# Per-token inverse roots in the norms, taken on 128x4 numbers and spread by unit-matrix products

## The chip, the core and the metric

The kernel runs on one core of one Trainium2 chip. The metric is the device time of one execution in microseconds (us). The kernel before was timed three times, and its median stands for it. One more execution was taken with the hardware profiler on; the stretches and rows below come from that one.

## What is computed

A two-layer trunk over 512 tokens of width 1024, in float32. Before each of its four sub-layers, and once at the end, it takes an RMS norm over the 1024 features of a token; the first four are followed by a shift and a scale per feature, the last one by a gain per feature:

```
def rms_norm(x, gain=None):
    y = xf * lax.rsqrt(jnp.mean(xf * xf, axis=-1, keepdims=True) + RMS_EPS)
    if gain is not None:
        y = y * gain
...
for layer in range(2):
    h = modulate(rms_norm(x), sh_m, sc_m)
    x = x + g_m * (dsa_mixer(h) if layer == 0 else gated_deltanet_mixer(h))
    h = modulate(rms_norm(x), sh_f, sc_f)
    x = x + g_f * peer_ffn(h)
return rms_norm(x, final_norm)
```

## The kernel before

The stream x lies in SBUF as `xT`, transposed: 8 blocks of 128 features on the partitions, 512 tokens along the free dimension. So a norm's sum runs over partitions, and the inverse root belongs to a column. Five norms are run, called norm0 to norm4. norm0 stands ahead of the attention, norm1 ahead of the first PEER stage, norm2 ahead of the gated DeltaNet, norm3 ahead of the second PEER stage, norm4 at the end.

Every engine has its own program, written out in order, and the programs meet at semaphores only. A norm is spread over the engines like this:

- **ScalarE** (ACT, `norm`, L1689) squares the 8 blocks of `xT` into `hT`, 128x512 numbers each (L1696).
- **TensorE** (PE) sums over the partitions, with a 128x128 matrix of ones as the stationary operand and a block of squares as the moving one, all into PSUM bank 2: every partition then holds the same 512 sums. A float32 product is issued as two passes. norm0, norm2 and norm4 sum 8 blocks (`add_square`, L511 to L518, 16 passes of 512 columns). In norm1 and norm3 GpSimd (POOL, L1645) adds the squares of blocks 0 to 6 into `hT[0]`, and PE sums that and block 7 (`norm_added`, L490, L494 and L496).
- ACT takes the square root of the 128x512 sums into `rstd` and frees bank 2 with it (L1698).
- **VectorE** (DVE, `norm`, L2218) takes the reciprocal of the 128x512 roots (L2221) and multiplies the 8 blocks by it (L2230).
- ACT applies scale and shift to each block (L1712) and rounds it to the high half of a float32r pair (L1707); DVE subtracts to get the low half (L2225). DVE's order is two products ahead, then by turns one low half and one product. PE starts the next stage's first tile block by block as these halves come (L539 in the attention, L839 in the DeltaNet, L736 to L738 with the transpose L723 in PEER). In norm4 ACT multiplies by the gain instead (L1715), and SP stores the output two blocks at a time (L1447).

What stands next to the norms in the engines' programs:

- In norm0, PE goes on to the modulations (L501): `ada_rows(0)` to `(3)` (L476, 16 passes each, stationary operands of 32 columns) into banks 2, 4, 2, 4, and between them `ada_columns` (L486, four one-column products with `ada_part` as the stationary operand, so 8 passes each). ACT copies each row group out of its bank (L1729), then splits the first two input weights (L1679, POOL L1471 takes their low halves). DVE adds the bias (L2210), and only then does ACT apply scale and shift.
- In norm1, PE goes on to `late_rows` (L695; L701, four groups of 16 passes, into banks 3, 4, 5 and 2, in that order), and then to the first PEER tile. `late_columns` (L711, 32 one-column passes) comes after the second tile.
- In norm1 and norm3, ACT splits two PEER weight tiles behind the root (`first_splits`, L1840), and POOL takes their low halves (L1512, two tiles).
- In norm2, ACT's squares are mixed with two weight splits (L1969).

`take(b)` makes PE wait until a bank is free, `full(b)` makes a reader wait until it is filled, and `marks` carries the counts from PE's program to the others'.

Of the kernel before, what the change touches and what calls it, by code (L numbers as in the profile page):

```python
# [12 lines left out]
ACT = mybir.ActivationFunctionType  # L13
# [3 lines left out]
P = 128  # L17
T = 512
TT = T // P
D = 1024  # L20
KD = D // P
# [122 lines left out]
def hybrid_trunk(nc, x_t, c_t, ada_w, ada_b, a_w_in, a_kv_norm, a_w_uk, a_w_uv, a_w_out, b_w_in, b_conv,  # L144
# [4 lines left out]
    def sem(name):  # L149
        if name not in sems:  # L150
            sems[name] = ctx.enter_context(nc.semaphore(name))
        return sems[name]

    def sb(name, shape, dt=F32, where=None):
        return (where or ctx).enter_context(nc.sbuf_tensor(name, shape, dt))
# [4 lines left out]
    with ctx:  # L160
        bank = [ctx.enter_context(nc.psum_tensor(f"bank{b}", [P, T], F32)) for b in range(8)]
        psum_full = [sem(f"psum_full{b}") for b in range(8)]
        psum_free = [sem(f"psum_free{b}") for b in range(8)]


        xT = sb("xT", [P, KD, T])
        hT = sb("hT", [P, KD, T])
        rstd = sb("rstd", [P, T])
        mods = sb("mods", [P, 2, 6 * KD])
        ident = sb("ident", [P, P])  # L170
        stacked = sb("stacked", [P, NARROW])
        ones = sb("ones", [P, P])
        eps = sb("eps", [P, 1])
        fnorm = sb("fnorm", [P, KD])
# [250 lines left out]
        marks = {}  # L425
# [3 lines left out]
        def _(pe):  # L429
            t = Tally(pe)  # L430

            def mark(stage):

                marks[stage] = {k: v for k, v in t.n.items() if isinstance(k, int) or k.startswith("split")}

            def take(b):

                pe.wait_ge(psum_free[b], t.turn(b))
# [42 lines left out]
            def ada_columns(n):  # L481
# [5 lines left out]
                                          ones[:, 0:1], start=True, stop=True)  # L487
                return mm

            def norm_added(stage, times):  # L490

                take(2)
                pe.wait_ge(sem("squares_added"), (KD - 2) * times)
                nc.tensor.matmul(bank[2][:, :], ones[:, :], hT[:, 0, :], start=True, stop=False)  # L494
                pe.wait_ge(sem("squares"), t.turn("squares", KD) + KD)
                nc.tensor.matmul(bank[2][:, :], ones[:, :], hT[:, KD - 1, :], start=False, stop=True  # L496
                                 ).then_inc(psum_full[2], 1)
                mark(stage)
                marks[stage][2] -= 1

            def modulations():  # L501
                mark("mod")
# [5 lines left out]
                        ada_columns(n - 1)  # L508
                ada_columns(3).then_inc(psum_full[3], 1)

            def add_square(k):  # L511

                if k == 0:
                    take(2)
                pe.wait_ge(sem("squares"), t.turn("squares") + 1)
                mm = nc.tensor.matmul(bank[2][:, :], ones[:, :], hT[:, k, :], start=(k == 0), stop=(k == KD - 1))
                if k == KD - 1:
                    mm.then_inc(psum_full[2], 1)  # L518

            def norm(stage):  # L520
                for k in range(KD):
                    add_square(k)
                mark(stage)
                marks[stage][2] -= 1

            def attention():
                mark("attn")
# [1129 lines left out]
        def _(act):  # L1657
            t = Tally(act)
# [27 lines left out]
                in_high(1)  # L1686
                act.wait_ge(sem("mods_ready"), 1)

            def norm(stage, gain=None, l=0, sh=0, sc=0, split=None, x_block=None, prelude=None, ahead=None):  # L1689
                sync(stage)  # L1690
                for k in range(KD):
                    if ahead:
                        ahead(k)
                    if x_block:
                        act.wait_ge(*x_block(k))
                    nc.scalar.activation(hT[:, k, :], xT[:, k, :], ACT.Square).then_inc(sem("squares"), 1)  # L1696
                full(2)
                nc.scalar.activation(rstd[:, :], bank[2][:, :], ACT.Sqrt, scale=1.0 / D, bias=eps[:, 0:1]  # L1698
                                     ).then_inc(psum_free[2], 1)
                if stage == "norm0":  # L1700
                    modulations()
                high = prelude() if prelude else None

                def high_of_input(k):

                    act.wait_ge(sem("act_step"), t.turn("act_step") + 1)
                    nc.scalar.activation(split[:, 0, k, :], hT[:, k, :], ACT.Copy).then_inc(sem("hx_high"), 1)  # L1707

                for k in range(KD):
                    act.wait_ge(sem("hn_ready"), t.turn("hn") + 1)  # L1710
                    if gain is None:
                        ins = nc.scalar.activation(hT[:, k, :], hT[:, k, :], ACT.Identity,  # L1712
                                                   bias=mods[:, l, sh + k:sh + k + 1], scale=mods[:, l, sc + k:sc + k + 1])
                    else:
                        ins = nc.scalar.activation(hT[:, k, :], hT[:, k, :], ACT.Copy, scale=gain[:, k:k + 1])  # L1715
                    if split is not None:
                        ins.then_inc(sem("act_step"), 1)
                        if k > 0:
                            high_of_input(k - 1)
                    else:  # L1720
                        ins.then_inc(sem("h_ready"), 1)
                if split is not None:
                    high_of_input(KD - 1)
                    act.sem_inc(sem("h_ready"), KD)
                return high
# [453 lines left out]
                 x_block=lambda k: (psum_free[k % 2], marks["norm3"][k % 2] - (KD // 2 - 1 - k // 2)),  # L2179
                 prelude=lambda: first_splits(1))  # L2180
            peer(1, high)
            act.wait_ge(sem("small_loaded"), 48)
            norm("norm4", gain=fnorm, x_block=lambda k: (psum_free[k], marks["norm4"][k]))


        @block.vector
        def _(dve):
# [5 lines left out]
            def full(b):  # L2193
                dve.wait_ge(psum_full[b], t.turn(b) + 1)

            def step(ins):

                ins.then_inc(sem("dve_step"), 1)
                dve.wait_ge(sem("dve_step"), t.turn("dve_step") + 1)
# [18 lines left out]
            def norm(stage, nth=None, to=None, between=None):  # L2218
                sync(stage)
                dve.wait_ge(psum_free[2], t.turn(2) + 1)  # L2220
                step(nc.vector.reciprocal(rstd[:, :], rstd[:, :]))  # L2221

                def low_of_input(k):
                    dve.wait_ge(sem("hx_high"), KD * nth + k + 1)
                    nc.vector.tensor_tensor(to[:, 1, k, :], hT[:, k, :], to[:, 0, k, :].bitcast(F32), ALU.subtract  # L2225
                                            ).then_inc(sem("hx_ready"), 1)

                behind = KD if between else 2
                for k in range(KD):
                    nc.vector.tensor_tensor(hT[:, k, :], xT[:, k, :], rstd[:, :], ALU.mult).then_inc(sem("hn_ready"), 1)  # L2230
                    if to is not None and k >= behind:
                        low_of_input(k - behind)
                if between:
                    between()
                if to is not None:
                    for k in range(KD - behind, KD):
                        low_of_input(k)

            def attention():
                sync("attn")  # L2240
# [640 lines left out]
```

## Time and profile before

| | us |
|---|---|
| median of 3 runs | 3599.19 |
| lowest and highest run | 3589.68, 3601.59 |
| the profiled execution, its own time | 3586.02 |
| span of the profiled execution | 3584.2 |
| PE busy | 3463.3 (97%) |
| DVE busy | 2604.0 (73%) |
| ACT busy | 1767.7 (49%) |
| POOL busy | 1120.5 (31%) |

In the rows further down, an instruction stands with its line in the kernel, its operation, and what it writes and reads ("out<-in"). Times are us from the span's start. A timeline row gives start, duration (of all, where several are merged: "x16"), engine, line, operation, and in brackets how long the engine sat idle before it and what released it. A row of a single line gives minimum, median and maximum duration in ns. The matmul durations include the way through the array, so passes that follow one another begin closer together than they last. PEclk is the clock granted to TensorE as a share of 2.4 GHz: 1.00 is 2.4 GHz and 0.50 is 1.2 GHz.

### The profile page before, as it was taken

To read this page: it belongs to the slowest core of one execution; us is meant where nothing else is said; L and a number is where in the kernel's file an instruction comes from. 1 tells how busy PE (TensorE), PEld (TensorE's weight loads), DVE (VectorE), ACT (ScalarE), POOL (GpSimd) and SP (SyncE) were. 2 spreads that over 40 slices of the span, in tenths; PEclk is the share of its full clock that TensorE was granted. 3 is DMA by queue.
4 is the path that set the end of the run, shared out by engine and by line. 5 is a ranking of instruction groups with operands and counts; after the bars stand their busy time and mean duration, and the time that the engine had idled before them with its cause. 6 is when DMAs were issued, how large, how long until landed. Compare 5 with 4: busy or idle time off the path is not lost.

```text
span 3584.2 us, 62733 instructions
## 1 busy us (share of the span) xinstructions
PE 3463.3 (97%) x19978; PEld 3144.9 (88%) x19978; DVE 2604.0 (73%) x4761; ACT 1767.7 (49%) x3216; POOL 1120.5 (31%) x852
## 2 busy tenths in 40 slices
PE   7988999999999999998999999899999999999998
PEld 5545799999999999997776688689999999999997
DVE  2654668579996888886887644585669996888886
ACT  3354445557884333335774133345557875333333
POOL 2100442434441222222664002343444442222221
PEclk8999999999999999999999999999999999999999
DMA  7654245799999999993457452235698999999995
GB/s 241 210 166 141 73 140 172 235 331 333 381 377 370 359 345 350 344 345 105 156 172 209 131 161 78 80 114 174 198 342 302 375 376 365 368 348 347 345 349 192
DMA packets 519774, 914.08 MB, mean 255 GB/s; under 512 B 70256, under 2 KB 359152, under 8 KB 511216
## 3 DMA queue, kind: packets, MB, share of 16 engines
q1 hardware_dynamic: 445936, 644.23, 52.4%
q0 software_dynamic: 73728, 268.47, 21.0%
q8 instruction: 59, 0.97, 0.1%
q14 instruction: 51, 0.42, 0.0%
HBM read 782.54 MB, written 130.02 MB: 255 GB/s over the span
## 4 chain that ended last, share of the span: by engine, by line
PE 87%; ACT 5%; DMA 3%; DVE 3%; issue 1%; SPq 0%; POOL 0%; DVEq 0%; ACTq 0%; POOLq 0%
PE bank L736 11%; PE bank L738 11%; PE bank L737 11%; PE bank L808 10%; PE bank L810 10%; PE bank L809 10%; PE bank L784 5%; PE bank L446 3%; PE bank L956 2%; PE bank L965 1%; PE bank L539 1%; PE bank L747 1%; DMA w_ring<-b_w_in 1%; PE bank L1030 1%; PE bank L1032 1%
## 5 line engine op out<-in xcount | busy, mean ns | idle before, releaser
L736 PE MATMUL bank<-hx,hl 128*128 128x384 f32 (+1 forms) x2304 | 798.0, 346 | 0.8 <-POOL hl L1512 0.8
L738 PE MATMUL bank<-hx,hl 128*128 128x384 f32 (+1 forms) x2304 | 785.7, 341 | 0.0
L737 PE MATMUL bank<-hx,hl 128*128 128x384 f32 (+1 forms) x2304 | 785.5, 341 | 0.0
L808 PE MATMUL bank<-W,hl 128*128 128x384 f32 x2048 | 688.8, 336 | 6.2 <-DVE W L2558 6.2
L810 PE MATMUL bank<-W,hl 128*128 128x384 f32 x2048 | 688.4, 336 | 0.0
L809 PE MATMUL bank<-W,hl 128*128 128x384 f32 x2048 | 688.3, 336 | 0.0
L1535 POOL DMA_INDIRECT rows<-p_v,erow x256 | 262.0, 1024 | 850.8 <-DVE xtok L2565 828.8
L1535 POOL DMA_INDIRECT rows<-p_u,erow x256 | 356.6, 1393 | 405.1 <-DVE rows L2491 367.2
L1840 ACT ACTIVATE hl<-hT 128x1024 fp32r<-128x1024 f32 x272 | 287.8, 1058 | 358.1 <-PE bank L810 303.4
L1840 ACT ACTIVATE hl<-w_ring 128x1024 fp32r<-128x1024 f32 x272 | 287.6, 1058 | 342.7 <-PE bank L810 304.7
L736 PEld LDWEIGHTS bank<-hx,hl 128*128 128x128 f32 x2304 | 434.6, 189 | 10.5 <-POOL hl L1512 1.0
L738 PEld LDWEIGHTS bank<-hx,hl 128*128 128x128 f32 x2304 | 433.3, 188 | 10.5
L737 PEld LDWEIGHTS bank<-hx,hl 128*128 128x128 f32 x2304 | 434.0, 188 | 8.6
L2400 DVE TENSOR_TENSOR hl<-w_ring,hl 128x1024 fp32r<-128x1024 f32 x220 | 269.5, 1225 | 193.2 <-ACT hl L1840 144.9
L808 PEld LDWEIGHTS bank<-W,hl 128*128 128x128 f32 x2048 | 385.4, 188 | 7.0 <-DVE hl L2400 5.5
L809 PEld LDWEIGHTS bank<-W,hl 128*128 128x128 f32 x2048 | 385.4, 188 | 0.0
L810 PEld LDWEIGHTS bank<-W,hl 128*128 128x128 f32 x2048 | 385.2, 188 | 0.0
L2400 DVE TENSOR_TENSOR hl<-hT,hl 128x1024 fp32r<-128x1024 f32 x220 | 269.5, 1225 | 117.7 <-ACT hl L1840 73.6
L2565 DVE SCALAR_TENSOR_TENSOR xtok<-rows,gtok,xtok 128x1024 f32<-128x1024 f32 x256 | 327.3, 1279 | 0.0
L2491 DVE SCALAR_TENSOR_TENSOR rows<-rows,xtok 128x1024 f32<-128x1024 f32 x256 | 303.5, 1218 | 1.1 <-DMA rows<-p_u,erow 1.1
L1907 ACT ACTIVATE oh<-oh,gT 128x128 f32<-128x128 f32 x768 | 235.6, 389 | 93.4 <-DVE oh L2520 93.4
L1874 ACT ACTIVATE hT<-bank 128x384 f32<-128x384 f32 x256 | 123.6, 483 | 263.3 <-PE bank L738 262.8
(355 smaller groups left out, 5411.0 us busy)
## 6 DMA issues: line engine op xcount, KB each, us to landing
w_ring<-p_u_t SPq DMA_DIRECT2D x128, 512.0 KB
hT<-p_u_t SPq DMA_DIRECT2D x128, 512.0 KB
w_ring<-p_v SPq DMA_DIRECT2D x128, 512.0 KB
hT<-p_v SPq DMA_DIRECT2D x128, 512.0 KB
act_scratch<-hT SPq DMA_DIRECT2D x256, 192.0 KB
g_scratch<-gst SPq DMA_DIRECT2D x48, 1024.0 KB
gg<-g_scratch SPq DMA_DIRECT2D x64, 768.0 KB
ua<-act_scratch SPq DMA_DIRECT2D x256, 192.0 KB
```

The costliest lines, as they stand in the source:

```text
L736: nc.tensor.matmul(bank[s][:, c:], hi, hx[:, 0, k, c:], start=(k == 0), stop=False)
L737: nc.tensor.matmul(bank[s][:, c:], hi, hx[:, 1, k, c:], start=False, stop=False)
L738: mm = nc.tensor.matmul(bank[s][:, c:], lo, hx[:, 0, k, c:], start=False, stop=(k == KD - 1))
L808: nc.tensor.matmul(bank[j][:, P:], hi, W[:, s, 0, :], start=first, stop=False)
L809: nc.tensor.matmul(bank[j][:, P:], hi, W[:, s, 1, :], start=False, stop=False)
L810: mm = nc.tensor.matmul(bank[j][:, P:], lo, W[:, s, 0, :], start=False, stop=last)
L1535: nc.gpsimd.indirect_dma_start(rows[:, r, :], None, table, bass.IndirectOffsetOnAxis(ap=erow[:, j:j + 1], axis=0)).then_inc(sem(f"row_load ...
L1840: nc.scalar.activation(hl[:, s, 0, :, :], raw(s), ACT.Copy).then_inc(sem(f"high_done{s}"), 1)
L1907: ins = nc.scalar.activation(oh[:, a, 1, j, :], oh[:, a, 1, j, :], ACT.Copy, scale=gT[:, ds(first + j, 1)])
L2400: nc.vector.tensor_tensor(hl[:, s, 1, :, :], raw(s), hl[:, s, 0, :, :].bitcast(F32), ALU.subtract).then_inc(sem(f"split_done{s}"), 1)
L2491: nc.vector.scalar_tensor_tensor(rows[:, r, :], rows[:, r, :], 1.0, xtok[:, :], ALU.mult, ALU.mult, accum_out=out).then_inc(sem("row_used" ...
L2565: nc.vector.scalar_tensor_tensor(xtok[:, :], rows[:, r, :], column, xtok[:, :], ALU.mult, ALU.add).then_inc(sem("row_used"), 1)
```

## The change

The square roots and reciprocals are taken once per token, on 128x4 numbers (token within a group of 128 on the partitions, four groups), and no longer on 128 equal copies. For this:

- PE's sums turn round (`sums`): the squares are the stationary operand, in four slices of 128 tokens, and one column of ones is the moving one. Each block costs four one-column products in place of one of 512 columns.
- ACT takes the root of 128x4 sums into the new tile `root`, and DVE its reciprocal.
- PE spreads the result (`spread`): for each of the four groups one product of the `root` column, broadcast over 128 columns, with the unit matrix, 128 columns wide, into bank 2. PE waits there for DVE's reciprocal.
- DVE's 8 products read the spread numbers out of bank 2, and DVE frees the bank behind the eighth product.
- norm4: DVE multiplies by gain and inverse root in one instruction per block, and ACT's products with the gain go.

```
+        root = sb("root", [P, TT])
...
+            def sums(k, first, last):
+                for q in range(TT):
+                    mm = nc.tensor.matmul(bank[2][:, q:q + 1], hT[:, k, q * P:(q + 1) * P], ones[:, 0:1],
+                                          start=(first and q == 0), stop=(last and q == TT - 1))
+                if last:
+                    mm.then_inc(psum_full[2], 1)
+
+            def spread(stage):
+                pe.wait_ge(sem("root_ready"), int(stage[-1]) + 1)
+                take(2)
+                for q in range(TT):
+                    mm = nc.tensor.matmul(bank[2][:, q * P:(q + 1) * P], root[:, q:q + 1].to_broadcast([P, P]), ident[:, :],
+                                          start=True, stop=True)
+                mm.then_inc(psum_full[2], 1)
+                mark(stage)
+                marks[stage][2] -= 2
+
             def norm_added(stage, times):
                 take(2)
                 pe.wait_ge(sem("squares_added"), (KD - 2) * times)
-                nc.tensor.matmul(bank[2][:, :], ones[:, :], hT[:, 0, :], start=True, stop=False)
+                sums(0, True, False)
                 pe.wait_ge(sem("squares"), t.turn("squares", KD) + KD)
-                nc.tensor.matmul(bank[2][:, :], ones[:, :], hT[:, KD - 1, :], start=False, stop=True
-                                 ).then_inc(psum_full[2], 1)
-                mark(stage)
-                marks[stage][2] -= 1
+                sums(KD - 1, False, True)
+                spread(stage)
...
             def norm(stage):
+                take(2)
                 for k in range(KD):
-                    add_square(k)
-                mark(stage)
-                marks[stage][2] -= 1
+                    pe.wait_ge(sem("squares"), t.turn("squares") + 1)
+                    sums(k, k == 0, k == KD - 1)
+                spread(stage)
...
                 full(2)
-                nc.scalar.activation(rstd[:, :], bank[2][:, :], ACT.Sqrt, scale=1.0 / D, bias=eps[:, 0:1]
+                nc.scalar.activation(root[:, :], bank[2][:, 0:TT], ACT.Sqrt, scale=1.0 / D, bias=eps[:, 0:1]
                                      ).then_inc(psum_free[2], 1)
+                t.turn(2)
...
-                for k in range(KD):
+                for k in range(KD if split is not None else 0):
                     act.wait_ge(sem("hn_ready"), t.turn("hn") + 1)
...
-                        ins = nc.scalar.activation(hT[:, k, :], hT[:, k, :], ACT.Copy, scale=gain[:, k:k + 1])
...
                 dve.wait_ge(psum_free[2], t.turn(2) + 1)
-                step(nc.vector.reciprocal(rstd[:, :], rstd[:, :]))
+                nc.vector.reciprocal(root[:, :], root[:, :]).then_inc(sem("root_ready"), 1)
+                full(2)
+                if to is None:
+                    for k in range(KD):
+                        nc.vector.scalar_tensor_tensor(hT[:, k, :], xT[:, k, :], fnorm[:, k:k + 1], bank[2][:, :],
+                                                       ALU.mult, ALU.mult).then_inc(sem("h_ready"), 1)
+                    return
...
                 for k in range(KD):
-                    nc.vector.tensor_tensor(hT[:, k, :], xT[:, k, :], rstd[:, :], ALU.mult).then_inc(sem("hn_ready"), 1)
-                    if to is not None and k >= behind:
+                    nc.vector.tensor_tensor(hT[:, k, :], xT[:, k, :], bank[2][:, :], ALU.mult).then_inc(sem("hn_ready"), 1)
+                    if k >= behind:
                         low_of_input(k - behind)
+                dve.wait_ge(sem("hn_ready"), KD * (nth + 1))
+                dve.sem_inc(psum_free[2], 1)
                 if between:
                     between()
```

## Rows read from the trace of the kernel before

**Rows 1.** The page: the chain that ended last, by engine.

```profile
PE 87%; ACT 5%; DMA 3%; DVE 3%; issue 1%; SPq 0%; POOL 0%; DVEq 0%; ACTq 0%; POOLq 0%
```

**Rows 2.** Single lines: the root, the reciprocal and the products of all five norms.

```profile
L1698 ACT ACTIVATE rstd<-bank,eps x5: 687/687/687, 20.3 to 3570.7; 128x512 f32<-128x512 f32 x5
...
L2221 DVE RECIPROCAL rstd<-rstd x5: 3352/3353/3354, 21.1 to 3571.4; 128x512 f32<-128x512 f32 x5
...
L2230 DVE TENSOR_TENSOR hT<-xT,rstd x40: 676/684/2875, 24.5 to 3579.0; 128x512 f32<-128x512 f32 x40
```

**Rows 3.** Timeline of norm4.

```profile
3561.36 5.36 DVE L2586 SCALAR_TENSOR_TENSOR xT<-bank,mods,xT 128x512 f32<-128x512 f32 x8 [9.83 <-PE bank L823]
...
3563.48 7.13 PE L516 MATMUL bank<-hT,ones 128*128 128x512 f32 x16 [1.40 <-ACT hT L1696]
...
3574.76 4.90 DVE L2230 TENSOR_TENSOR hT<-xT,rstd 128x512 f32<-128x512 f32 x8
3575.49 5.01 ACT L1715 ACTIVATE hT<-hT,fnorm 128x512 f32<-128x512 f32 x8 [4.15 <-DVE hT L2230]
```

**Rows 4.** Timeline of norm2.

```profile
1653.20 7.13 PE L516 MATMUL bank<-hT,ones 128*128 128x512 f32 x16 [1.40 <-ACT hT L1696]
...
1664.48 1.90 DVE L2230 TENSOR_TENSOR hT<-xT,rstd 128x512 f32<-128x512 f32 x3
```

**Rows 5.** Timeline of norm0 and the modulations behind it.

```profile
11.80 8.50 PE L516 MATMUL bank<-hT,ones 128*128 128x512 f32 x16 [11.80 <-ACT hT L1696]
...
21.17 3.64 PE L476 MATMUL bank<-ada_ring,cond 128*32 128x512 f32 x32 [0.87 <-ACT rstd L1698]
...
33.00 3.64 PE L476 MATMUL bank<-kT,cond 128*32 128x512 f32 x16 [0.72 <-DMA kT<-ada_w]
...
36.57 3.57 PE L486 MATMUL bank<-ones,ada_part 128*128 128x1 f32 x16
```

**Rows 6.** Timeline of norm1: POOL's and DVE's work, the end of PEER's first tile.

```profile
366.86 4.72 POOL L1512 TENSOR_TENSOR hl<-w_ring,hl 128x1024 fp32r<-128x1024 f32 x2 [0.87 <-ACT hl L1840]
...
369.25 4.08 DVE L2230 TENSOR_TENSOR hT<-xT,rstd 128x512 f32<-128x512 f32 x3
...
380.85 0.69 DVE L2225 TENSOR_TENSOR hx<-hT,hx 128x512 fp32r<-128x512 f32 x1
...
384.50 0.40 PE L738 MATMUL bank<-hx,hl 128*128 128x512 f32 x1
```

**Rows 7.** Timeline of norm3: the products and the first low half.

```profile
2281.58 4.00 DVE L2230 TENSOR_TENSOR hT<-xT,rstd 128x512 f32<-128x512 f32 x3
...
2286.48 0.69 DVE L2225 TENSOR_TENSOR hx<-hT,hx 128x512 fp32r<-128x512 f32 x1 [0.90 <-ACT hx L1707]
```

**Rows 8.** PE's timeline around the 32 one-column passes behind PEER's second tile.

```profile
389.96 0.39 PE L738 MATMUL bank<-hx,hl 128*128 128x512 f32 x1
390.19 3.80 PE L711 MATMUL bank<-ones,rows 128*128 128x1 f32 x32
393.85 2.06 PE L747 MATMUL bank<-keys,qm 128*128 128x128 f32 x8
```

**Rows 9.** PE in stretches of 1 us: stretch, length, busy (count), PEclk, DMA share, GB/s.

```profile
36.00:37.00 1.00, 1.00 (x6) 0.50 1.05 377
...
394.00:395.00 1.00, 1.00 (x5) 0.50 0.00 0
```

**Rows 10.** Nearest forms: broadcast product, root and reciprocal of 128x4, products from PSUM and SBUF.

```profile
1697.36 1.05 PE L873 MATMUL bank<-tri,gsel 128*128 128x128 f32 x8
...
L2119 ACT ACTIVATE ssq<-ssq,eps x16: 284/287/310, 2062.4 to 2185.7; 128x4 f32<-128x4 f32 x16
...
L2742 DVE RECIPROCAL ssq<-ssq x16: 161/171/172, 2064.6 to 2189.4; 128x4 f32<-128x4 f32 x16
...
L2660 DVE TENSOR_TENSOR amat<-amat,BS x16: 691/1328/1675, 1717.7 to 1931.7; 128x512 f32<-128x512 f32 x16
...
L2663 DVE TENSOR_TENSOR pack<-bank,eDT x16: 675/678/684, 1718.3 to 1933.3; 128x512 f32<-128x512 f32 x16
```

More of the change, by code:

```diff
@@ L509, in modulations @@
                 ada_columns(3).then_inc(psum_full[3], 1)
[L511 to L518, printed above, removed]
             def norm(stage):
+                take(2)
                 for k in range(KD):
-                    add_square(k)
-                mark(stage)
-                marks[stage][2] -= 1
+                    pe.wait_ge(sem("squares"), t.turn("squares") + 1)
+                    sums(k, k == 0, k == KD - 1)
+                spread(stage)
             def attention():
@@ L1687, in modulations, with norm @@
                 act.wait_ge(sem("mods_ready"), 1)
-            def norm(stage, gain=None, l=0, sh=0, sc=0, split=None, x_block=None, prelude=None, ahead=None):
+            def norm(stage, l=0, sh=0, sc=0, split=None, x_block=None, prelude=None, ahead=None):
                 sync(stage)
@@ L1707, in high_of_input @@
                     nc.scalar.activation(split[:, 0, k, :], hT[:, k, :], ACT.Copy).then_inc(sem("hx_high"), 1)
-                for k in range(KD):
+                for k in range(KD if split is not None else 0):
                     act.wait_ge(sem("hn_ready"), t.turn("hn") + 1)
[L1711 to L1714, printed above, removed]
-                        ins = nc.scalar.activation(hT[:, k, :], hT[:, k, :], ACT.Copy, scale=gain[:, k:k + 1])
[L1716 to L1721, printed above, removed]
+                    ins = nc.scalar.activation(hT[:, k, :], hT[:, k, :], ACT.Identity,
+                                               bias=mods[:, l, sh + k:sh + k + 1], scale=mods[:, l, sc + k:sc + k + 1])
+                    ins.then_inc(sem("act_step"), 1)
+                    if k > 0:
+                        high_of_input(k - 1)
                 if split is not None:
@@ L2181, in _ @@
             peer(1, high)
-            act.wait_ge(sem("small_loaded"), 48)
-            norm("norm4", gain=fnorm, x_block=lambda k: (psum_free[k], marks["norm4"][k]))
+            norm("norm4", x_block=lambda k: (psum_free[k], marks["norm4"][k]))
         @block.vector
@@ L2229, in norm @@
                 for k in range(KD):
-                    nc.vector.tensor_tensor(hT[:, k, :], xT[:, k, :], rstd[:, :], ALU.mult).then_inc(sem("hn_ready"), 1)
-                    if to is not None and k >= behind:
+                    nc.vector.tensor_tensor(hT[:, k, :], xT[:, k, :], bank[2][:, :], ALU.mult).then_inc(sem("hn_ready"), 1)
+                    if k >= behind:
                         low_of_input(k - behind)
+                dve.wait_ge(sem("hn_ready"), KD * (nth + 1))
+                dve.sem_inc(psum_free[2], 1)
                 if between:
                     between()
-                if to is not None:
-                    for k in range(KD - behind, KD):
-                        low_of_input(k)
+                for k in range(KD - behind, KD):
+                    low_of_input(k)
             def attention():
```

## The prediction

> **What bounds the kernel now.** I read the page's chain first: TensorE (PE) carries 87% of what ended last, ACT 5%, DVE 3% [rows 1]. A norm costs time only where PE stands still, so next come the single lines: each norm takes one root of 687 ns and one reciprocal of 3353 ns, one behind the other, on 128x512 numbers [rows 2]. Then the timelines of the five norms, since each has other work around it. In norm4 and norm2 PE's sums follow one another without a break, 7.13 us for 16 passes of 512 columns, and the products start 11.28 us after the sums' start in both (3574.76 less 3563.48, 1664.48 less 1653.20) [rows 3, 4]. In norm0 what follows is not the products but the modulations, whose last columns end at 40.1 [rows 5]. In norm1 and norm3 the first three products take 4.08 and 4.00 us, in norm2 1.90 [rows 4, 6, 7]: one reaches 2875 ns against a median of 684 [rows 2], while POOL takes low halves [rows 6].
>
> **The sums.** 8 blocks times 4 slices times 2 passes make 64 one-column passes for 16 wide ones. The nearest rows have this very form. Behind PEER's second tile 32 of them took 3.80 us, 0.12 us each [rows 8]; in the modulations 16 took 3.57 us, 0.22 each [rows 5], and there the granted clock was 0.50, so 1.2 GHz [rows 9]. Which of 64 x 0.12 = 7.7 and 64 x 0.22 = 14.1 us it is decides this case. In rows 8 the last wide product started at 389.96; PE then ran nothing but one-column passes until 394.0, and from 394 on the clock was 0.50 [rows 8, 9]. In rows 5 it was low through the one-column passes from 36.57 to 40.1, with PE busy all the while [rows 9]. I conclude that such passes neither hold the clock nor lift it, and give norm4 and norm2 the same fall. Their stage's wide products had ended when DVE's first update started at 3561.36 [rows 3], 2.1 us ahead of the sums; in rows 8 the clock was gone 3.6 us behind the last wide product. That leaves 1.5 us, 12 passes, at 0.12, and 52 at 0.22: 1.4 + 11.4 = 12.8 us for 7.13, so +5.7 in each.
>
> The Trainium skill ("TensorE: Matmul & The Clock Gate", "LDWEIGHTS (loading the stationary operand)") counts a weight load by its columns alone, 128 / 1.2 = 107 ns, whatever the clock; by that the 64 passes would take 6.8 us at either level, as an estimate, and the result would be the one of the first rival. The trace differs: 0.12 and 0.22 us.
>
> **Root, reciprocal, spread.** From sums to products the chain now holds root and reciprocal, 11.28 - 7.13 = 4.15 us with their gaps. After: a root of 128x4, 0.29; a reciprocal of 128x4, 0.17 [rows 10]; 8 passes of 128 columns, 1.05 us at full clock [rows 10] and 2.06 at half [rows 8]; some 0.3 for the hand-overs. So 1.8 or 2.8 us: a gain of 1.4 (half clock) to 2.3.
>
> **The products** read bank 2. A product with one PSUM operand lasts 678 ns [rows 10], as long as now, but eight in a row come every 0.67 us (5.36 / 8) for 0.61 (4.90 / 8) [rows 3]: +0.4 over a norm. DVE's new wait, for its own eighth product, has only the last low halves and norm0's small additions behind it, and that product is at most one instruction old: nothing. SP's and POOL's queues keep their order.
>
> Norm by norm, on PE's path:
>
> norm4: +5.7 - 1.4 = +4.3 to the first product. Two blocks are then ready 1.4 us later, where with ACT's gain products it takes about 2.0 (0.73 to ACT's first, two of 0.63) [rows 3]: -0.6. The stores behind it are the same. **+3.7.**
>
> norm2: +5.7 - 1.4 + 0.4. **+4.7.**
>
> norm3: only blocks 0 and 7 are summed, 16 one-column passes (1.9 us) for 4 wide ones, half of them ahead of the last square: nothing. Root to product gains 1.4 to 2.3. And the first products need not stand behind POOL: amid POOL's work in the DeltaNet, products from PSUM never left 675 to 684 ns, while those from two SBUF tiles reached 1675 [rows 10]. Late next is DVE's first low half, again from two SBUF tiles. POOL holds it until about 2283.5 (its end in norm1 is 2.3 us behind the first product's start [rows 6], so 2283.9 here [rows 7], less 0.4 for the shorter root). It started at 2286.48 [rows 7], so it and all behind it come some 3 us earlier, and a little more as DVE is ahead of ACT. **-3.4**; bounds -4 and -1 (PSUM products held too).
>
> norm1: the same for DVE, but two new waits in PE's queue. `late_rows` is queued behind `spread`'s wait for the reciprocal, and its fourth group takes bank 2, which DVE frees only behind its eighth product and the low half of block 5. That half ends at 381.5 now [rows 6], so at 378.5. PEER's first tile is queued behind that group: 16 passes, 1.8 us at full clock (3.64 / 2 [rows 5]), then the 8 blocks of the tile, no longer beside DVE's and ACT's halves but after them, some 0.85 us each (three passes and a transpose): 387.1. PE idles ahead of the fourth group, so I add 1.4 us for a clock that starts low, as in norm0 (16 passes of sums in 8.50 us for 7.13 [rows 3, 5]). 388.5 for 384.9 [rows 6]: **+3.6**, bounds +2 and +6.5 (half clock throughout).
>
> norm0: the root is hidden now, behind modulations that wait for a load until 33.0 [rows 5]. That cover holds only since `ada_rows(0)` can start at 21.17, once ACT has read bank 2. After the change the bank is free behind DVE's eighth product. The sums start at 11.80 with the clock low (8.50 us now for 7.13 [rows 3, 5]), and by the argument above nothing lifts it: 14.1 us, to 25.9. With 2.8 to the products and 8 x 0.67 the bank is free at 34.1. Then PE has two row groups in a row, 3.64 us each at half clock [rows 5]. They are 512 columns wide, so I let them lift the clock as the sums do now, after 2.8 us (1.4 lost at half speed): 12 passes, and the other 20 at 0.114 (3.64 / 32 [rows 5]), to 39.2. The rest at full clock: two groups of 1.82, four column groups of 8 x 0.12, and 0.6 for an evacuation that PE waits for. That ends at 47.3 for 40.1. **+7.2**, bounds 0 (full clock from the start) and +16 (half throughout).
>
> Sum: 3.7 + 4.7 - 3.4 + 3.6 + 7.2 = **+16 us**. Nothing behind absorbs it: SP's loads of the attention and of PEER wait for the same tiles and move along. The profiled execution took 3586.0, so 3602 for its like. It lies 13.2 us under the median of the runs, 3599.2, to which I add the 16: **3615 us**, 0.4% slower. About 0.3%, 11 us, is what a measurement of this kernel can tell from no change.
>
> **Rivals.** First: a PE that is never idle keeps the full clock through one-column passes. Then 64 of them take 7.7 us, +0.6, and the chain behind gains 2.3: norm2 -1.3, norm4 -2.3, norm3 -3.4, norm1 +2; norm0 nothing, since `ada_rows(0)` starts near 28 and the load of 33.0 hides it. Sum -5: 3594, within 0.3%, so not slower. It decides at the 394.0 of rows 8, where the clock was gone after 3.8 us of such passes; that speaks against it, and for it only that one fall is one row. The Trainium skill ("TensorE: Matmul & The Clock Gate", Part 1) has the gate follow how busy the engine has been; read plainly, that is this rival. The trace speaks against that reading.
>
> Second: the row groups of 32 stationary columns don't lift the clock in norm0. For it: the group at 33.0 ran its whole 3.64 us at half clock. Against: it stood alone, and here two follow each other. Price: +16 for +7.2, so 3624.
>
> Third: PSUM products stand behind POOL as well. Then norm3 gains 1 for 3.4, and norm1's halves come 2.4 later: 3620. Rows 10 speak against it.
>
> **How the numbers follow.** Forecast 0.60, first rival 0.16, second 0.16, third 0.08. The forecast's own bounds (norm0 +5 to +12, norm1 +2 to +6.5) and the 12 us over which three runs spread put a quarter of it within 0.3%. A quarter of the first rival is faster by more than that, the rest the same; of the other two nearly all is slower. That makes 0.04, 0.25 and 0.71. The range takes in the second and third and the upper part of the first: 3597 to 3631.
>
> **What would show it.** In the changed profile the sums of norm2 and norm4 last near 12.8 us, in passes of 0.12 and then 0.22, PEclk falling to 0.50 within them; `ada_rows(0)` starts near 34 and the last column ends near 47; norm1's fourth row group waits for DVE, and the first tile ends near 388.5; in norm3 the first products last 0.68, and the first low half starts 3 us sooner. Sums of 7.7 us in norm2 and norm4 would make the forecast wrong, and so would modulations of norm0 that end before 43.

## The result and the profile after

The change makes the kernel a little slower. 14 runs of each gave a median of 3607.01 us (3597.91 to 3621.17) for the changed kernel beside 3596.90 (3582.50 to 3607.92) for the one before. The ratio is 1.0029, with a 95% interval of 1.0015 to 1.0043: +10.4 us, from +5.4 to +15.5 (the medians lie 10.1 apart). That is just at the 0.3% below which the prediction counted a difference as no change; the interval leaves no room for a gain. The profiled execution of the changed kernel took 3605.43 us, its span 3603.3.

The spans of the two profiled executions lie 19.1 us apart. About half of that, 10.1 us, lies in the second PEER stage, which no edit touches: from norm3's first PEER transpose to DVE's first update ahead of norm4 it took 1273.9 us before and 1284.0 after. In a second execution of the changed kernel it took 1272.3, and in one of the kernel before with another order in norm1 alone 1284.3. The first PEER stage scatters as much: from DVE's first update behind the first attention to its first update ahead of norm2, two executions of the kernel before took 1328.8 and 1338.8 us. Read the five norms, then, and not the span.

In the page of the changed kernel the chain by engine, which answers to [rows 1], has moved from PE to DVE:

```profile
PE 82%; DVE 7%; ACT 5%; DMA 3%; issue 2%; SPq 0%; DVEq 0%; POOL 0%; ACTq 0%
```

Timeline of norm0 in the changed kernel, which answers to [rows 5]: L495 are the sums, L506 the spread, L477 and L487 the modulations' rows and columns, L551 the attention's first tile.

```profile
12.55 13.78 PE L495 MATMUL bank<-ones,hT 128*128 128x1 f32 x64 [12.55 <-ACT hT L1708]
...
26.98 2.08 PE L506 MATMUL bank<-ident,root 128*128 128x128 f32 x8 [0.64 <-DVE root L2227]
29.09 4.87 DVE L2242 TENSOR_TENSOR hT<-xT,bank 128x512 f32<-128x512 f32 x8 [2.17 <-PE bank L506]
34.17 5.32 PE L477 MATMUL bank<-ada_ring,cond 128*32 128x512 f32 x32 [5.11 <-DVEq L2246]
...
45.09 1.95 PE L487 MATMUL bank<-ones,ada_part 128*128 128x1 f32 x16
...
46.85 4.65 POOL L1483 TENSOR_TENSOR iw<-w_ring,iw 128x1024 fp32r<-128x1024 f32 x2 [44.08 <-ACT iw L1691]
...
47.28 1.94 DVE L2221 TENSOR_SCALAR mods<-mods 128x8 f32<-128x8 f32 x1
...
52.19 0.77 PE L551 MATMUL bank<-hxa,iw 128*128 128x512 f32 x1 [5.16 <-DVE hxa L2237]
```

The 64 passes take 13.78 us, 0.215 each: the pace that norm4's have further down at a listed clock of 0.50. (For the first 47 us the list has 1.00 throughout, also where row groups of one form start at the one speed and end at the other; there the durations are the better witness.) PE then stands for 5.11 us until DVE has freed bank 2. From the first sums to the first attention tile it is 39.64 us; before it was 31.89, from the 11.80 of [rows 5] to this row:

```profile
43.69 0.77 PE L539 MATMUL bank<-hxa,iw 128*128 128x512 f32 x1 [3.54 <-DVE hxa L2225]
```

Timeline of norm1, which answers to [rows 6]: L713 are the late row groups, L750 the first PEER tile, L723 the late columns behind the second tile.

```profile
369.15 0.26 ACT L1710 ACTIVATE root<-bank,eps 128x4 f32<-128x4 f32 x1
...
370.44 4.68 POOL L1524 TENSOR_TENSOR hl<-w_ring,hl 128x1024 fp32r<-128x1024 f32 x2 [0.18 <-ACT hl L1847]
371.69 3.64 PE L713 MATMUL bank<-vA,cond 128*32 128x512 f32 x16
371.80 1.88 DVE L2242 TENSOR_TENSOR hT<-xT,bank 128x512 f32<-128x512 f32 x3 [2.17 <-PE bank L506]
...
381.86 3.23 PE L713 MATMUL bank<-prob,cond 128*32 128x512 f32 x16 [2.95 <-DVEq L2246]
...
391.60 0.40 PE L750 MATMUL bank<-hx,hl 128*128 128x512 f32 x1
...
397.29 3.63 PE L723 MATMUL bank<-ones,rows 128*128 128x1 f32 x32
```

Three products now end in 1.88 us, although POOL is at work (4.08 in [rows 6]). The fourth row group waits 2.95 us for DVE. From the root to the late columns it is 28.14 us; before it was 25.05, from this root to the 390.19 of [rows 8]:

```profile
365.14 0.69 ACT L1698 ACTIVATE rstd<-bank,eps 128x512 f32<-128x512 f32 x1 [1.34 <-PE bank L496]
```

norm2 and norm4 (which answer to [rows 4] and [rows 3]), and norm3's first products and first low half ([rows 7]):

```profile
1661.87 10.31 PE L495 MATMUL bank<-ones,hT 128*128 128x1 f32 x64 [1.40 <-ACT hT L1708]
...
1674.85 1.89 DVE L2242 TENSOR_TENSOR hT<-xT,bank 128x512 f32<-128x512 f32 x3 [2.17 <-PE bank L506]
...
2285.26 0.94 PE L495 MATMUL bank<-ones,hT 128*128 128x1 f32 x8
...
2289.74 1.88 DVE L2242 TENSOR_TENSOR hT<-xT,bank 128x512 f32<-128x512 f32 x3 [1.25 <-PE bank L506]
...
2292.54 1.98 DVE L2237 TENSOR_TENSOR hx<-hT,hx 128x512 fp32r<-128x512 f32 x1 [0.91 <-ACT hx L1720]
...
2294.78 0.45 PE L735 MATMUL bank<-ident,hT 128*128 128x128 f32 x1 [5.08 <-DVE hx L2237]
...
3580.89 10.97 PE L495 MATMUL bank<-ones,hT 128*128 128x1 f32 x64 [1.40 <-ACT hT L1708]
...
3594.54 5.36 DVE L2231 SCALAR_TENSOR_TENSOR hT<-xT,fnorm,bank 128x512 f32<-128x512 f32 x8 [2.17 <-PE bank L506]
```

The start of norm3's sums and its first PEER transpose before:

```profile
2274.64 1.02 PE L494 MATMUL bank<-hT,ones 128*128 128x512 f32 x2
...
2287.43 0.45 PE L723 MATMUL bank<-ident,hT 128*128 128x128 f32 x1 [9.99 <-DVE hx L2225]
```

Stretches of norm4 after, in the profile that has its sums at 3580.89 (length, then PE, PEld, DVE, ACT and POOL with counts, PEclk, DMA share, GB/s):

```profile
3582.00:3584.00 2.00, 2.00 (x20) 2.00 (x19) 2.00 (x4) 1.91 (x4) 0.00 (x0) 1.00 0.00 0
3584.00:3586.00 2.00, 2.00 (x12) 2.00 (x11) 0.13 (x1) 1.96 (x3) 0.00 (x0) 0.51 0.00 0
```

PE is busy all through both, with nothing but one-column passes. The granted clock falls from 1.00 to 0.50 between them, and passes that began 0.11 us apart begin 0.21 apart (the counts, 20 and 12, take in those that a stretch cuts). The wide products had ended before DVE's update started at 3578.77.

The same five stretches in us, in the two profiled executions above first, then in those of the experiments below that have the same code there:

| norm, stretch | old form | new form | predicted | measured (means) |
|---|---|---|---|---|
| norm0, first sums to first attention tile | 31.89, 30.13, 31.58, 30.47 | 39.64, 39.74, 40.00, 39.85, 40.85 | +7.2, to the last columns | +9.0 |
| norm1, root to late columns | 25.05, 25.02 | 28.14, 28.14, 28.03, 28.06, 27.80 | +3.6 | +3.0 |
| norm2, sums to first product | 11.28 in four | 12.98, 12.92, 15.93, 14.72 | +4.7, with the products | +2.9 |
| norm3, sums to first PEER transpose | 12.79, 12.79, 12.80 | 9.52 in seven | -3.4 | -3.3 |
| norm4, sums to first product | 11.28 in four | 13.65, 15.43, 15.48, 14.72 | +4.3 | +3.5 |
| norm4, first product to the end (one step for two) | 9.43 to 9.44 in three | 8.76 to 8.78 in seven | -0.6 | -0.7 |

They add up to +14.4 us. In the two profiled executions alone norm0 gives 7.8, norm1 3.1, norm2 1.7, norm3 -3.3 and norm4 1.7 (2.4 less 0.7): +11.0. Both lie inside the measured +5.4 to +15.5.

### The profile page after: what moved, and what is told of

The parts are those of the page before. It is cut to its first block, busy times and chain, and to the rows that moved or that the text cites. A ratio compares the mean times of both kernels' runs of the same rounds, so it can differ in the third digit from the quotient of the medians.

```text
span 3603.3 us, 63130 instructions
## 1 busy us (share of the span) xinstructions
PE 3491.0 (97%) x20186; PEld 3187.2 (88%) x20186; DVE 2588.6 (72%) x4761; ACT 1760.6 (49%) x3208; POOL 1125.9 (31%) x852
## 4 chain that ended last, share of the span: by engine, by line
PE 82%; DVE 7%; ACT 5%; DMA 3%; issue 2%; SPq 0%; DVEq 0%; POOL 0%; ACTq 0%
PE bank L748 10%; PE bank L750 10%; PE bank L749 10%; PE bank L820 10%; PE bank L821 10%; PE bank L822 10%; PE bank L796 5%; PE bank L968 2%; PE bank L977 1%; DVE prod L2719 1%; PE bank L495 1%; DVE oh L2533 1%; PE bank L551 1%; PE bank L759 1%; PE bank L1042 1%
## 5 line engine op out<-in xcount | busy, mean ns | idle before, releaser
L750 PE MATMUL bank<-hx,hl 128*128 128x384 f32 (+1 forms) x2304 | 785.4, 341 | 0.0
L750 PEld LDWEIGHTS bank<-hx,hl 128*128 128x128 f32 x2304 | 433.1, 188 | 10.4
```

What stands on the lines that cost most here:

```text
L750: mm = nc.tensor.matmul(bank[s][:, c:], lo, hx[:, 0, k, c:], start=False, stop=(k == KD - 1))
```

## The experiments

**Both kernels once more,** with no edit, to see what repeats.

> The kernel before once more, unchanged, for the scatter of its stages. Theory: the 10 us by which the second PEER stage (from the loads behind norm3 to the first update of x ahead of norm4) was longer in the profile of the changed kernel is scatter between executions, so this run's stage differs by several us from the 1264.8 us of the first profile (2296.6 to 3561.4), while its norms repeat to 0.1 us: 11.28 us from sums to products in norm2 and norm4. Rival: the stage repeats within 1 us at 1264.8, and the 10 us belong to the change.

> The changed kernel once more, unchanged. Theory: norm2 and norm4 need 10.3 to 12.8 us for the sums, by where in them the clock falls, and 13 to 15 us to the first product; the first attention tile starts 39.6 us after the first sums start (52.19 less 12.55), within 1 us; the second PEER stage differs from 1274.9 us (2303.9 to 3578.8) by several us. Rival: that stage repeats within 1 us, so that 10 us of it are the change's.

They took 3592.45 and 3598.52 us. The kernel before repeats norm1 to norm4 to a few hundredths of a us, and norm0, with its waits for loads, to 1.8; its second PEER stage repeats to 1.2 us, not the several that were expected. In the changed kernel that stage differs by 11.7 us between two executions, so the 10 us of the first aren't the change's. Its norm0 to norm3 repeat to 0.1. Its norm4 doesn't: the sums took 12.74 us, not 10.97. Sums and stretches of norm4 in the second execution of the changed kernel:

```profile
3572.20 12.74 PE L495 MATMUL bank<-ones,hT 128*128 128x1 f32 x64 [1.40 <-ACT hT L1708]
```

```profile
3572.00:3574.00 2.00, 1.80 (x14) 1.80 (x14) 2.00 (x4) 1.92 (x4) 0.00 (x0) 0.85 0.03 8
3574.00:3576.00 2.00, 2.00 (x11) 2.00 (x11) 1.44 (x3) 1.91 (x4) 0.00 (x0) 0.50 0.00 0
```

The program is the same. With 0.85 as the mean of 2 us at 1.00 and 0.50, the clock fell some 1.2 us into the sums here; in the first execution it was 3 us. So this term has a spread of its own: the eight such sums in four executions that have norm2 and norm4 as the change has them took 10.31, 10.97, 10.24, 12.74, 13.25, 12.80, 12.04 and 12.04 us, a mean of 11.80, and the fall came 0.6 to 4.0 us into them.

**Another bank for norm0's spread,** so that `ada_rows(0)` needn't wait for DVE.

```
+        def spread_bank(stage):
+            return 5 if stage == "norm0" else 2
```

(and `bank[spread_bank(stage)]` for `bank[2]` wherever the spread is written, read and freed)

> The changed kernel with one edit: in norm0 the inverse roots are spread into bank 5, so that bank 2 is free again once ACT has read the sums. Theory (the held bank is norm0's cost): ada_rows(0) starts right behind the spread, near 29.2 in place of 34.17 (both less the scatter of the first load), the modulations' last column ends 5 us sooner, near 42, and so does the start of the first attention tile, near 47. Rival (the 64 one-column passes at half clock are the cost, and the modulations would wait for their load anyway): the first attention tile starts within 1 us of 52.2.

Timeline of its norm0 (L480 rows, L490 columns, L556 the first attention tile):

```profile
28.79 4.16 PE L480 MATMUL bank<-ada_ring,cond 128*32 128x512 f32 x32
...
38.56 1.95 PE L490 MATMUL bank<-ones,ada_part 128*128 128x1 f32 x16
...
45.67 0.76 PE L556 MATMUL bank<-hxa,iw 128*128 128x512 f32 x1 [5.16 <-DVE hxa L2243]
```

The rows start as soon as the spread is done, and from the first sums (12.36) to the first attention tile it is 33.31 us, 6.7 less than the new form's mean of 40.0. So 6.7 of norm0's 9.0 us are the wait for bank 2 and what follows from it, as far as one execution shows. The other 2.3 I put down to the slower sums, less what the waits for loads hide of them; that is argued and not measured by itself.

The whole execution took 3598.14 us, 0.4 less than the changed kernel beside it. Of the 6 us, 4.5 were still there at the end of the first attention (its last product at 360.95 for 365.40), and the stages behind gave them back; one execution can't say more, since those stages differ by as much between two executions of one kernel.

**Wide products between the sums,** to hold the clock in norm2 and norm4: behind blocks 1, 3 and 5.

```
                 for k in range(KD):
                     pe.wait_ge(sem("squares"), t.turn("squares") + 1)
                     sums(k, k == 0, k == KD - 1)
+                    if stage != "norm0" and k in (1, 3, 5):
+                        pe.wait_ge(psum_free[1], t.now(1))
+                        nc.tensor.matmul(bank[1][:, :], ones[:, :], hT[:, k, :], start=True, stop=True)
```

> The changed kernel with three wide products of float32 (512 columns, two passes each, 2.6 us in all) put in between the sums of norm2 and norm4, behind blocks 1, 3 and 5, into bank 1, where nobody reads them. Theory (the sums lose by the clock, which falls while only one-column passes run): PEclk stays at 1.00 through the sums, all 64 one-column passes come every 0.11 to 0.12 us, sums and added products together take 9.8 to 10.3 us in spite of the 2.6 us added (10.3 and 11.0 before), the spread 1.05 in place of 2.08, and the first product comes 11.5 to 12.2 us after the sums' start. Rival (the passes cost by their number, whatever the clock): the sums take 2.6 us longer, 12.9 and 13.6 us, and the first product comes at 15.6 and 16.3 us.

The remedy did harm. PE's timeline of its norm2 (L538 are the added products), and stretches of the same time:

```profile
1667.85 2.53 PE L495 MATMUL bank<-ones,hT 128*128 128x1 f32 x16 [1.40 <-ACT hT L1711]
1670.24 2.05 PE L538 MATMUL bank<-hT,ones 128*128 128x512 f32 x2
```

```profile
1668.00:1670.00 2.00, 2.00 (x15) 2.00 (x16) 2.00 (x4) 1.97 (x4) 1.23 (x1) 0.76 0.03 8
1670.00:1672.00 2.00, 2.00 (x4) 1.06 (x5) 1.09 (x2) 2.00 (x5) 1.86 (x1) 0.50 0.00 0
...
1680.00:1684.00 4.00, 4.00 (x14) 2.97 (x14) 0.00 (x0) 0.00 (x0) 0.00 (x0) 0.50 0.00 0
```

The clock was gone before the first wide product started, and three of them didn't bring it back. Each pair of wide passes then held PE for 1.85 us from its start to the next pass's, 0.89 being the price at full clock (7.13 / 8 [rows 3]). The sums lasted 17.9 us (1667.85 to 1685.74), and the execution 3614.77, beside 3598.52 for the changed kernel.

**A wide product behind every block but the last,** from the first block on, since in the run above the first one came too late.

```
-                    if stage != "norm0" and k in (1, 3, 5):
+                    if stage != "norm0" and k < KD - 1:
```

> The changed kernel with a wide product (128x512 ones by a block of squares, two passes, result unused) behind the one-column passes of each of the first seven blocks, in norm2 and norm4; three of them, behind every second block, left the clock at 0.50. Theory: it is the wide columns that count, and from the first block on there are enough of them, as in the kernel before, where wide sums with the same idle time ahead held 1.00. Then PEclk stays 1.00 through the sums, which with the added products last 64 x 0.11 + 7 x 0.89 = 13.3 us in both norms. Rival: one-column passes of a block are enough to bring the clock down, whatever stands between them: PEclk 0.50 from 2 to 4 us behind the sums' start, and 24 to 28 us for the sums (64 x 0.215 + 7 x 2.05 = 28.1 at half speed throughout).

The rival came true. Stretches of its norm4, whose sums start at 3598.28:

```profile
3598.00:3600.00 2.00, 1.72 (x10) 1.32 (x11) 2.00 (x4) 1.92 (x4) 0.00 (x0) 0.89 0.03 8
3600.00:3602.00 2.00, 2.00 (x9) 1.49 (x7) 1.52 (x3) 1.92 (x4) 0.00 (x0) 0.50 0.00 0
...
3602.00:3622.00 20.00, 20.00 (x59) 13.80 (x59) 0.00 (x0) 1.47 (x2) 0.00 (x0) 0.50 0.00 0
```

The clock falls some 1.3 us into the sums (0.89 as the mean of the first 2 us), just behind the start of the first wide product at 3599.20, and stays at 0.50 for the 22 us up to 3622, although PE is busy in all of them and more than half of the time (1.85 of each 3.4 us) goes into 512-column passes. The last sums end at 3622.91, 24.6 us after the first, and the execution took 3636.44 us, beside 3584.88 for the kernel before. The kernel before, with the same 1.40 us of idle time ahead of its sums and wide passes alone, held 1.00 from 3570 to 3577 in its second execution. So here the fall comes with the one-column passes, and wide ones between them neither prevented nor undid it. What does it, their one column or the load of a new operand ahead of each, these runs don't tell; nor was it tried to put wide products ahead of the first sums.

**DVE's eight products first in norm1,** in the changed kernel.

```
-                behind = KD if between else 2
+                behind = KD if between or stage == "norm1" else 2
```

> The changed kernel, with DVE's eight products of norm1 put ahead of all its low halves. Theory: the fourth row group of norm1 stands behind DVE's eighth product, because it needs bank 2 (2.95 and 2.84 us of idle time ended by DVE in the two looks at the changed kernel). With the products first, eight times 0.61 us, bank 2 is free some 5 us after the first product, before the third row group has ended, and the fourth follows it with under 0.5 us of idle time: from the last product of the last attention head to the late columns 28.2 to 28.8 us, for 31.3 in the changed kernel and 29.6 in the kernel before. Rival: the first PEER tile is really set by ACT's high and DVE's low halves, which the reordering only delays; then the idle time moves behind the fourth group, with DVE or ACT as its releaser, and the stretch stays within 1 us of 31.3.

Timeline of its norm1, which answers to that of the changed kernel above:

```profile
372.63 0.27 ACT L1710 ACTIVATE root<-bank,eps 128x4 f32<-128x4 f32 x1
...
375.17 2.38 PE L713 MATMUL bank<-vA,cond 128*32 128x512 f32 x16
375.28 4.87 DVE L2242 TENSOR_TENSOR hT<-xT,bank 128x512 f32<-128x512 f32 x8 [2.17 <-PE bank L506]
377.38 3.61 PE L713 MATMUL bank<-probT,cond 128*32 128x512 f32 x32
...
380.81 1.89 PE L713 MATMUL bank<-prob,cond 128*32 128x512 f32 x16
...
394.59 3.63 PE L723 MATMUL bank<-ones,rows 128*128 128x1 f32 x32
```

The wait is gone, and so is more than the wait. From the last attention product (369.47) to the late columns it is 25.1 us, below the 28.2 to 28.8 of the theory; from the root 21.96, for 28.14 in the changed kernel and 25.0 in the one before. Most of the surplus over the 2.95 us of the wait is the clock, in two parts. In the changed kernel it fell again 0.5 us behind PE's pause, and the fourth group took 3.23 us (PEclk 0.59 in 382 to 384, 0.56 in 384 to 386). Here PE never pauses, PEclk is 1.00 from 377 to 385, and that group takes 1.89. The other part isn't shown to come from the order: the first three groups took 1.4 us less, since the clock rose sooner, 3.5 us behind the root for 6.4. PE does the same work up to there in both kernels, and in the five executions with norm1 as the change has it the first group took 1.92 to 3.64 us. So up to 1.4 of the 6.2 us may be luck.

The execution took 3598.05 us, beside a median of 3592.64 for the kernel before; a single one can't show a gain of this size in the whole.

**The new form only where it gains:** norm1, with the products first, and norm3; old sums, root and reciprocal in norm0, norm2 and norm4, with norm4's one step kept.

```
-                    sums(k, k == 0, k == KD - 1)
-                spread(stage)
+                    mm = nc.tensor.matmul(bank[2][:, :], ones[:, :], hT[:, k, :], start=(k == 0), stop=(k == KD - 1))
+                mm.then_inc(psum_full[2], 1)
...
+                spread = stage in ("norm1", "norm3")
+                by = bank[2] if spread else rstd
```

> The new form only where POOL has added the squares before (norm1, with products first, and norm3); the old wide sums, root and inverse in norm0, norm2 and norm4, with norm4's last two steps still as one. Theory (each norm's cost is its own and adds up): first sums to first attention tile back to 30 to 32 us (39.6 in the changed kernel), norm2 sums to first product 11.3 (13.0), norm4 11.3 (13.6) and its end 0.6 sooner than before for the missing ACT products; norm1 1.0 to 1.3 better than before, norm3 3.3 better. In all 5 us below the kernel before, a ratio of 0.9986 (0.997 to 1.000), and 15 below the changed kernel. Rival (what a norm gains is given back in the stage behind it, which waits for loads): every norm's stretch comes out as above, but the ratio is not below 0.9995.

It beats the kernel before, and so the changed one too, which is the slower of the two: 3583.91 us (12 runs) beside 3592.64 for the kernel before (17 runs), a ratio of 0.9971 (0.9953 to 0.9989), so -10.4 us, between -16.9 and -4.0. The rival falls with the upper end. Timeline rows at the start and the end of the stretch of norm0, norm1 and norm3:

```profile
12.14 9.03 PE L535 MATMUL bank<-hT,ones 128*128 128x512 f32 x16 [12.14 <-ACT hT L1710]
...
42.61 0.77 PE L553 MATMUL bank<-hxa,iw 128*128 128x512 f32 x1 [3.51 <-DVE hxa L2248]
...
360.64 0.27 ACT L1713 ACTIVATE root<-bank,eps 128x4 f32<-128x4 f32 x1
...
382.61 3.63 PE L725 MATMUL bank<-ones,rows 128*128 128x1 f32 x32
...
2276.31 0.95 PE L495 MATMUL bank<-ones,hT 128*128 128x1 f32 x8
...
2285.82 0.45 PE L737 MATMUL bank<-ident,hT 128*128 128x128 f32 x1 [4.15 <-DVE hx L2248]
```

norm0 is back at 30.47 us, norm2 (1654.16 to 1665.44) and norm4 (3561.76 to 3573.04) are at 11.28. norm1 takes 21.97 from the root, 3.1 less than before, and norm3 9.51, 3.3 less. From DVE's first update in norm4 to the end of the span it is 22.2 us for 22.8 before. Together -7.0, inside the interval; the expected -5 had norm1 too small by 2. As in the run before this one, the first row group of norm1 took only 2.39 us, so the same 1.4 us may be luck.

**The order alone,** in the kernel before, to see whether norm1's gain needs the new form: the edit of the products, nothing else.

> The kernel before (wide sums, wide root and inverse in every norm), with one thing of the mixed kernel: in norm1 DVE's eight products ahead of all its low halves. It asks how much of the mixed kernel's norm1 (25.1 us from the last product of the last attention head to the late columns, for 29.5 and 29.7 in two looks at the kernel before) needs the new form. Theory: the order alone gains little here, since no matrix product waits for these products in the old form and the first ones, read from SBUF, still end only with POOL's low half: about 1 us sooner, 28.2 to 28.8 us. Rival: the order does it all, because the first PEER tile then runs through without waiting for single low halves: 25 to 26 us, and the new form is worth nothing in norm1.

Its time was 3599.34 us, beside 3591.59 for the kernel before, one execution each and less apart than executions of one kernel are. Timeline of its norm1:

```profile
364.54 0.69 ACT L1698 ACTIVATE rstd<-bank,eps 128x512 f32<-128x512 f32 x1 [0.86 <-PE bank L496]
...
368.65 7.08 DVE L2230 TENSOR_TENSOR hT<-xT,rstd 128x512 f32<-128x512 f32 x8
...
376.59 0.45 PE L723 MATMUL bank<-ident,hT 128*128 128x128 f32 x1 [5.08 <-DVE hx L2225]
```

Neither view holds: from the root to the late columns (390.56) it is 26.02 us, 1.0 more than before. The products, read from SBUF beside POOL's work, take 7.08 us for 4.87, PE stands 5.08 us for the first low half, and it starts the tile at PEclk 0.50 (376 to 380). Here, then, the order pays only with products that POOL doesn't hold.

## Why the prediction was right, and where its sizes were off

The direction was right and so was the mechanism; the size was too high. +16 us was forecast, +10.4 measured, with +15.5 as the upper end; the 3615 us lie 8 above the median of 3607, and 2.3 of that come from the kernel before, whose median was that much lower in 14 runs than in 3. That the norms together come near the forecast is in part luck: norm0 lost more than forecast, norm2 and norm4 less. Step by step:

- **The sums' clock: right.** The passes take 0.11 to 0.12 us and then 0.21, with PEclk falling to 0.50 within them and PE busy all the while. The first rival (a busy PE keeps its clock) is refuted by the stretches of norm4. By the formula for a weight load in the Trainium skill ("TensorE: Matmul & The Clock Gate", "LDWEIGHTS (loading the stationary operand)"), which names no clock, the 64 passes would take an estimated 6.8 us; they took 10.2 to 13.8.
- **The sums' length in norm2 and norm4: the mis-sized term.** "12.8 us for 7.13, so +5.7 in each" put the fall 1.5 us into the sums, from a single fall, 3.6 us behind the last wide product in [rows 8] (nearer 3.1: PEclk is 0.75 as the mean of 393 to 394, so the fall was at 393.5 and not at 394.0). It came 0.6 to 4.0 us into them: the sums' mean is 11.8, so +4.7, and in the first profiled execution 10.3 and 11.0, so +3.2 and +3.8.
- **Products from PSUM: the +0.4 was wrong.** Eight in a row took 4.87 us, 0.61 apart, as from SBUF. The 0.67 taken for them belongs to the three-operand step that norm4 uses (5.36 us for 8 from PSUM, and 5.39 from SBUF in the kernel with both forms).
- **Root, reciprocal, spread: right.** 2.7 us from the sums' end to the first product at half clock (12.98 - 10.31), for 2.8.
- **norm0: right in its places.** `ada_rows(0)` started at 34.17 (34.1 forecast) and the last columns ended at 47.04 (47.3). The sums started 0.75 us later than before, though, so counted from there the columns end 34.5 us after it for a forecast of 35.5, and the loss up to them is 6.2 us in these two executions for 7.2. The 32 passes lifted the clock on their way, 5.32 us where half speed would have been 7.3, so the second rival falls too. Not in the sum: the DVE instruction behind the columns that adds 1 to the scales took 1.94 us, until the first of POOL's two products had ended. But with the old norm0 it took 1.95 as well in two of four executions (0.3 in the other two, where POOL's product was nearly done), so this goes with how the two meet and belongs to both kernels.
- **norm1: right.** Counted from the root, the fourth group started after 12.7 us (13.4 forecast: 378.5 less the 365.14 of the old root) and the tile's eighth block ended after 22.9 (23.4 forecast). The 1.4 us added for a low clock were right too: the fourth group took 3.23 for 1.89.
- **norm3: right,** -3.3 for -3.4, and by the step that was given: products from PSUM pass POOL by, and the low half behind them doesn't (1.98 us, until 2294.5). The third rival falls with it.

The chances: 0.71 stood on slower by over 0.3%, 0.25 on within 0.3%. The ratio of 1.0029 is at the edge between them; the range 3597 to 3631 holds the median of 3607.

One difference stays open. From the last attention product to norm1's root the kernel before took 4.5 and 4.6 us, and the changed one 3.2 both times, because PE then didn't wait for POOL's sum of squares (2.10 us before, "<-POOL hT L1645"). Counted from that product the change costs norm1 1.7 us, not 3.1. The kernel with the other bank, which has the same code there, took 4.7, so it isn't the edit alone; and it isn't the time at which the attention ends, since that was earliest of all in the kernel with both forms (357.48), which took 3.2. What decides it was not tried.

## What to carry to other kernels

Turning a reduction round, so that the data are the stationary operand and one column moves, makes a small result but may cost more than the wide product it replaces: 64 passes ran at half the clock for most of the time (10 to 14 us, for 7.1 with wide products at full clock), while 16 of them cost nothing in norm3 (2.72 us from the first sum to the last, for 2.79). Use it where few blocks are summed and the engine behind is the bound. And when a short-lived scratch value moves into a PSUM bank, look up who takes that bank next: here the wait for it was three quarters of norm0's loss, and in norm1 putting its readers first turned a loss of 3.1 us into a gain of 3.1, of which up to 1.4 may be a clock that happened to rise sooner.

## What the runs showed that was not expected

- Wide products between one-column passes didn't bring the clock back, even with more than half of PE's time in them: 0.50 for 22 us with PE busy throughout.
- The same program's clock falls at different places in a norm: sums of 10.97 and of 12.74 us in two executions of norm4.
- A wait of 2.95 us on PE cost more than itself: in all five executions that have such a wait there (2.84 to 5.79 us) the clock fell within it or up to 0.7 us behind it, and the group that follows took 3.02 to 3.45 us for 1.89. Neither execution without the wait shows that fall.
- DVE is held by POOL also in an instruction that reads a single tile from SBUF: 128x8 numbers in 1.94 us, for 0.17 where the same line runs without POOL at work. In all ten executions the instruction that meets POOL's product ends 0.02 to 0.03 us behind that product's end. The Trainium skill ("SBUF — State Buffer", "SBUF: two separate sides") has the two engines lock one another out of a shared port; the trace agrees for products of two SBUF tiles (7.08 us for eight) and for their escape by PSUM (4.87).
